# Expert loads in another order, the last sums turned as they are added, and a first block of the next layer that is not held

## The diff under test

The order of a group's loads is another: the second up matrix (`up`, 1) stands ahead of the gate matrices 0 and 1. The scatter uses banks 0, 1, 3 and 2 instead of 5, 6, 3 and 4; each of its four adds signals for itself, and the waits for the adds move from the gather and the turned hidden values to the first products of the next group. At the start of `fox0` TensorE transposes each pair of tiles as soon as its adds are done, waiting on constants of the adds' semaphore instead of on `moe_done`; ScalarE's and VectorE's parts are interleaved with the weight units, and the first token unit waits for each high and low pair by itself. SyncE no longer holds block 1 of `fox0` behind `moe_done`. The first half of block 0 signals another semaphore, for which the first two units wait alone. The last scaling of the final norm goes from VectorE to ScalarE.

```diff
 GATE_BUFFERS, UP_BUFFERS, DOWN_BUFFERS = (4, 5, 2, 3), (9, 6, 7, 8), (0, 1, 4, 5)
-ISSUES = (("gate", 2), ("gate", 3), ("up", 0), ("gate", 0), ("gate", 1), ("up", 1), ("up", 2), ("up", 3),
+ISSUES = (("gate", 2), ("gate", 3), ("up", 0), ("up", 1), ("gate", 0), ("gate", 1), ("up", 2), ("up", 3),
           ("down", 0), ("down", 1), ("down", 2), ("down", 3))
...
 X_BANKS = (6, 7, 4, 5)
+SCATTER_BANKS = (0, 1, 3, 2)
 X_GAIN = {"ssd": VCOL["norm_mix"], "fox0": FIRST_GAIN, "gla": VCOL["norm_w"] + 8, "gdn": VCOL["norm_w"] + 16, "fox1": VCOL["norm_w"] + 24}
...
 own = 32 + 16 * (NQ - 1) if b >= 2 else 64 + 16 * (NQ - 2) + 32
-return ssd_fills(b) + own + 32 * ((n - RING_BASE["fox0"]) // SLOTS + 1)
+first = 16 if b == (RING_BASE["fox0"] - RING_BASE["moe"]) % SLOTS else 0
+return ssd_fills(b) + own + 32 * ((n - RING_BASE["fox0"]) // SLOTS + 1) - first
...
     sp.wait_ge(*released(n - SLOTS))
-for dst, src in halves:
-    sp.dma_start(dst, src).then_inc(ready[i], 16)
+for h, (dst, src) in enumerate(halves):
+    sp.dma_start(dst, src).then_inc(s["columns_loaded"] if n == RING_BASE["fox0"] and h == 0 else ready[i], 16)
...
     load_small(late, s["late_loaded"])
-if l == "fox0" and i == 1:
-    sp.wait_ge(s["moe_done"], 1)
 if l == "ssd" and i == 0:
...
     act.wait_ge(s["columns_loaded"], 16)
+elif UNIT_BASE["fox0"] <= u < UNIT_BASE["fox0"] + 2:
+    act.wait_ge(s["columns_loaded"], 32)
 else:
...
         af(hn[:, t, :], x_res[:, t, :], ACT.Square, accum_out=ss[:, t:t + 1]).then_inc(s["ss_ready"], 1)
+    high(n + 4)
     small_high(name, w, cols)
-    high(n + 4)
+    high(n + 5)
     for t in range(NT):
...
         af(sqf[:, t * D:(t + 1) * D], vtm[:, t, :], ACT.Square, accum_out=ss[:, 8 + t:9 + t]).then_inc(s["ss_ready"], 1)
+    high(n + 6)
+    act.wait_ge(s["gained"], NT + 1)
+    for t in range(NT):
+        af(x_res[:, t, :], vtm[:, t, :], ACT.Copy, scale=ss[:, 4 + t:5 + t]).then_inc(s["x_ready"], 1)
 else:
...
 inverse_root(ss[:, 8:10], ss[:, 2:4], ss[:, 6:8])
+dve.wait_ge(s["x_ready"], X_BEFORE["fox0"])
 x = v.tensor_tensor(ss[:, 4:6], ss[:, 4:6], ss[:, 8:10], ALU.mult)
...
     link(v.tensor_scalar(ss[:, 2:4], ss[:, 0:2], 1.0 / D, EPS, ALU.mult, ALU.add))
-done = (s["rstd_ready"], ROOTS.index(name) + 1) if name in ROOTS else None
+done = (s["rstd_ready"], ROOTS.index(name) + 1) if name in ROOTS else (s["gained"], NT + 1)
 inverse_root(ss[:, 4:6], ss[:, 2:4], ss[:, 6:8], done)
...
         dst = x_res[:, t, n * BLK:(n + 1) * BLK]
-        x = v.tensor_tensor(dst, bank[[5, 6, 3, 4][k]][:], dst, ALU.add)
-    x.then_inc(s["moe_acc"], 1)
+        v.tensor_tensor(dst, bank[SCATTER_BANKS[k]][:], dst, ALU.add).then_inc(s["moe_acc"], 1)
...
 dve.sem_inc(s["moe_h"], 1)
-dve.sem_inc(s["moe_acc"], 1)
+for _ in range(4):
+    dve.sem_inc(s["moe_acc"], 1)
 select_tokens(0)
...
     v.tensor_tensor(vtm[:, t, :], x_res[:, t, :], rows[:].rearrange("p a b -> p (a b)"), ALU.mult).then_inc(s["gained"], 1)
+low(UNIT_BASE["fox0"] + 4)
 token_scale("final")
-low(UNIT_BASE["fox0"] + 4)
-dve.wait_ge(s["gained"], NT)
-for t in range(NT):
-    v.tensor_scalar(x_res[:, t, :], vtm[:, t, :], ss[:, 4 + t:5 + t], None, ALU.mult).then_inc(s["x_ready"], 1)
-dve.wait_ge(s["x_ready"], X_BEFORE["fox0"])
+low(UNIT_BASE["fox0"] + 6)
...
 if name == "fox0":
+    x_lows(name, (0,))
+    low(n + 1)
+    x_lows(name, (1,))
     low(n + 2)
-    x_lows(name, range(4))
+    x_lows(name, (2, 3))
     low(n + 3)
...
     pe.wait_ge(s["x_loaded"], 16 * (NT + 1))
-elif name == "fox0":
-    pe.wait_ge(s["moe_done"], 1)
 else:
...
 if name == "fox0":
-    turn_x(name, 0)
-    turn_x(name, 1)
+    turn_summed()
 if KINDS[name][0] == "tokens":
...
     for m in range(UNITS):
-        pe.wait_ge(s["x_low"], 4 * v + m + 1)
-        token_unit([bank[b + t][:] for t in range(NT)], n + m, m, True, True)
+        token_unit([bank[b + t][:] for t in range(NT)], n + m, m, True, True, 4 * v + m + 1, split=("x_high", "x_low"))
         if m == 0 and name != "fox0":
...
-def token_unit(banks, u, m, first, last, pair=None, ends=(0, KD - 1), between=None):
+def token_unit(banks, u, m, first, last, pair=None, ends=(0, KD - 1), between=None, split=("out_high", "out_low")):
...
     if pair is not None:
-        pe.wait_ge(s["out_high"], pair)
+        pe.wait_ge(s[split[0]], pair)
     pe.wait_ge(s["high_ready"], u + 1)
...
     if pair is not None:
-        pe.wait_ge(s["out_low"], pair)
+        pe.wait_ge(s[split[1]], pair)
     for dst, k, tt, j in spots:
...
 pe.wait_ge(s["moe_yd"], it + 1)
-pe.wait_ge(s["moe_xg"], g * 4 + 8)
 for k in range(4):
     t, n = k // 2, k % 2
-    mm(bank[[5, 6, 3, 4][k]][:], m_gt[:, t * P:(t + 1) * P], m_y[:, n, :],
+    mm(bank[SCATTER_BANKS[k]][:], m_gt[:, t * P:(t + 1) * P], m_y[:, n, :],
        start=True, stop=True).then_inc(s["moe_scat"], 1)
...
 pe.wait_ge(s["moe_h"], it + 1)
+pe.wait_ge(s["moe_acc"], it * 4 + 4)
 for j in range(0, STEPS_UP, 2):
     if j == STEPS_UP // 2 and first:
-        gather(0, 1, range(KD // 2, KD))
+        gather(0, range(KD // 2, KD))
     if j == STEPS_UP - 2:
-        gather(g + 1, it + 1)
+        gather(g + 1)
     quarters = first and j == 0
...
 pe.wait_ge(s["moe_h"], q + 1)
+pe.wait_ge(s["moe_acc"], q * 4 + 4)
 pe.wait_ge(s["moe_xg"], q * 4 + 4)
...
         turn_gates(q)
-        gather(q + 1, q + 1)
+        gather(q + 1)
     w = landed(what, buffers)
...
 with pe.Fori(1, passes) as p:
-    gather(p * (NQ + 1), p * NQ + 1)
+    gather(p * (NQ + 1))
...
             half_quad(q, p * NQ + q, p * (NQ + 1) + q, ov_slot, ov_used)
+    pe.wait_ge(s["moe_acc"], passes * (4 * NQ) + 4)
+
+def turn_summed():
+
+    for b in range(4):
+        for t in range(NT):
+            pe.wait_ge(s["moe_acc"], 4 * NQ + 2 * t + b // 2 + 1)
+            for j in (0, 1):
+                k = 2 * b + j
+                x = tr(b2(X_BANKS[b])[:, j, t * P:(t + 1) * P], x_res[:, t, k * P:(k + 1) * P], ident[:])
+        x.then_inc(s["x_turned"], 1)
```

More of the change, by code:

```diff
@@ L2697, in _, with gather @@
             x.then_inc(s["rt_rank"], 1)
-            def gather(g, acc, ks=range(KD)):
+            def gather(g, ks=range(KD)):
                 pe.wait_ge(s["moe_sel"], g + 1)
-                pe.wait_ge(s["moe_acc"], acc)
                 pe.wait_ge(s["hn_ready"], 2 * (max(ks) // 4) + 2)
@@ L2734, in turn_hidden @@
                 pe.wait_ge(s["moe_htc"], it + 2)
-                pe.wait_ge(s["moe_acc"], it + 1)
             def down(c, n, e, w):
@@ L2842, in first_slot @@
                 return halves_of(buffer(b))
-            gather(0, 1, range(KD // 2))
+            gather(0, range(KD // 2))
             half_quad(0, 0, 0, first_slot, s["ring_used"], True)
```

## What the kernel has to compute

```python
# experts: each token goes to 2 of 32 experts; w_gate, w_up: (32, 1024, 512), w_down: (32, 512, 1024)
def run_block(args):
    xb, e = args
    return (jax.nn.silu(xb @ w_gate[e]) * (xb @ w_up[e])) @ w_down[e]
out = zeros.at[row_token].add(ys * row_gate[:, None])
h = h + out
h = rmsnorm(h, final_norm)            # end of the first block

# the first of the four mixers, on the normed h
q, k, v, z, f_logit = jnp.split(rms_norm(h, norm_w[0]) @ w_in, ...)   # w_in: (1024, 4 * 1024 + 8)
```

## Where the time went without the edit

| | |
|---|---|
| time, median of 3 runs (1245.5 to 1249.12) | 1245.68 us |
| profiled execution: its own time | 1245.92 us |
| its span | 1244.1 us |
| busy: TensorE, VectorE, ScalarE | 1044.6, 644.6, 444.9 us |
| read from HBM | 312.52 MB |
| chain that ended last: TensorE, transfers, VectorE | 69%, 21%, 5% |

### One profiled run, no edit

One profiled execution on the slowest core, in us unless ns is written; L12 is line 12 of the kernel. 1 busy time (PEld: TensorE's weight loads), 2 busy tenths in 40 slices (PEclk: granted clock), 3 DMA queues, 4 the chain that ended last, 5 costly groups with the idle time before them and its releaser, 6 DMA issues.

```text
span 1244.1 us, 18883 instructions
## 1 busy us (share of the span) xinstructions
PE 1044.6 (84%) x7747; PEld 788.3 (63%) x7747; DVE 644.6 (52%) x1294; ACT 444.9 (36%) x697; POOL 8.3 (1%) x36
## 2 busy tenths in 40 slices
PE   8999989966466565656568999999999999999998
PEld 7999866622121212212124789898789989878896
DVE  6887588520101010101114777767577977666685
ACT  5554434300000000000003556546356663256563
POOL 1000000000000000000000000000000000000000
PEclk9999999998787877887789999999999999999999
DMA  9675347999999999999998973344424540057600
GB/s 299 176 255 203 136 153 267 370 389 428 429 428 429 428 427 429 429 429 428 428 424 293 290 241 136 136 157 159 159 93 173 169 109 3 1 142 224 210 1 34
DMA packets 85587, 314.63 MB, mean 253 GB/s; under 512 B 15491, under 2 KB 17786, under 8 KB 71946
## 3 DMA queue, kind: packets, MB, share of 16 engines
q1 hardware_dynamic: 82448, 310.77, 66.3%
q0 software_dynamic: 352, 2.11, 0.4%
q10 hardware_dynamic: 2714, 0.71, 0.3%
HBM read 312.52 MB, written 1.06 MB: 252 GB/s over the span
## 4 chain that ended last, share of the span: by engine, by line
PE 69%; DMA 21%; DVE 5%; ACT 3%; issue 2%; SPq 1%; DVEq 0%; ACTq 0%
DMA normed<-in_w_down 12%; PE bank L2417 8%; PE bank L2426 8%; PE bank L2421 8%; DMA normed<-in_w_gate 7%; PE bank L2721 6%; PE bank L2406 6%; PE bank L2399 6%; PE bank L2403 6%; PE bank L2739 6%; DMA spare<-in_w_up 2%; PE bank L2332 1%; PE bank L2308 1%; PE bank L2899 1%; DVE w_l L1322 1%
## 5 line engine op out<-in xcount | busy, mean ns | idle before, releaser
L1322 DVE TENSOR_TENSOR w_l<-ring,w_h 128x1024 fp32r<-128x1024 f32 x204 | 246.3, 1221 | 81.8 <-ACT w_h L764 80.7
L764 ACT ACTIVATE w_h<-ring 128x1024 fp32r<-128x1024 f32 x204 | 213.7, 1057 | 160.1 <-PE bank L2406 82.1
L2721 PE MATMUL bank<-cm 128*32 128x512 f32 x240 | 117.9, 664 | 82.6 <-DMA normed<-in_w_gate 72.5
L2417 PE MATMUL bank<-w_h,hnT_h 128*128 128x512 f32 x480 | 134.9, 403 | 6.3 <-ACT hnT_h L859 2.1
L2426 PE MATMUL bank<-w_l,hnT_h 128*128 128x512 f32 x480 | 129.4, 391 | 2.0 <-DVE w_l L1322 2.0
L2421 PE MATMUL bank<-w_h,hnT_l 128*128 128x512 f32 x480 | 128.8, 390 | 0.0
L2721 PEld LDWEIGHTS bank<-cm 128*32 128x32 f32 x240 | 26.9, 121 | 159.1 <-issue 159.0
L2739 PE MATMUL bank<-ring,cm 128*32 128x512 f32 x256 | 62.5, 703 | 65.4 <-DMA normed<-in_w_down 65.4
L2426 PEld LDWEIGHTS bank<-w_l,hnT_h 128*128 128x128 f32 x480 | 89.6, 188 | 22.8 <-DVE w_l L1322 3.8
L2417 PEld LDWEIGHTS bank<-w_h,hnT_h 128*128 128x128 f32 x480 | 86.5, 189 | 25.7 <-issue 3.9
L2421 PEld LDWEIGHTS bank<-w_h,hnT_l 128*128 128x128 f32 x480 | 90.1, 188 | 19.9
(11 more groups left out here) (449 smaller groups left out, 1655.3 us busy)
## 6 DMA issues: line engine op xcount, KB each, us to landing
spare<-in_w_up SPq DMA_DIRECT2D x21, 2048.0 KB, 22.9
ring<-in_fox_w_in SPq DMA_DIRECT2D x32, 1024.0 KB, 11.2
ring<-in_w_gate SPq DMA_DIRECT2D x14, 2048.0 KB, 28.7
ring<-in_w_down SPq DMA_DIRECT2D x12, 2048.0 KB, 33.8
ring<-in_w_in SPq DMA_DIRECT2D x21, 1024.0 KB, 10.9
cm<-in_w_up SPq DMA_DIRECT2D x7, 2048.0 KB, 26.7
cm<-in_w_gate SPq DMA_DIRECT2D x7, 2048.0 KB, 9.8
normed<-in_w_gate SPq DMA_DIRECT2D x7, 2048.0 KB, 14.1
```

The source lines that it names most:

```text
L764: af(part(w_h, u, width), w, ACT.Copy).then_inc(s["high_ready"], 1)
L1322: v.tensor_tensor(part(w_l, u, width), w, part(w_h, u, width).bitcast(F32), ALU.subtract).then_inc(s["low_ready"], 1)
L2417: mm(dst, hnT_h[:, k, tt], wh[:, j, :], start=(first and k == ends[0]), stop=False)
L2721: return mm(bank[a][CAP * e:CAP * (e + 1), :], m_xg[:, r, CAP * e:CAP * (e + 1)], w, start=(r == 0), stop=(r == KD - 1), tile_position=(0, ...
```

## Measured

Change in run time: +0.19%.

The kernel was slower, by a little: 1248.23 us median (22 runs, 1246.38 to 1254.66) against 1245.84 us of the kernel before (22 runs in the same sessions). The ratio is 1.0019, with a 95% interval of 1.001 to 1.0028. That is 2.4 us more, where the terms of the forecast add up to 2.9 us less. The profiled execution took 1246.38 us (span 1244.6 us), the quickest of the 22; the median lies 1.85 us above it, and no trace shows where that goes.

What follows compares the result with a forecast made beforehand. The expert stage was taken as bound by its weight stream, 428 to 429 GB/s. Terms +0.7 - 2.8 - 1.5 + 0.7 = -2.9 us, perhaps somewhat more, gave 1242.3 us, between 1239.3 and 1245.0.

Steps and rivals of the forecast that it cites:

- The gap in the weight stream filled, every later load 2.9 us earlier: Between the first two expert groups: a second up matrix fills the starved queue, so every later transfer lands 2.9 us earlier.
- Price of the new load order in the last group, +0.7 us: Last expert group: last gate matrix one place later, gate products start at 635.9, up products near 649.5, 0.7 us later.
- Transposes and parts pair by pair, -2.8 us: Handover to next layer: first projection product begins about 0.5 us after the last add instead of 3.3, 2.8 us less.
- Block 1 not held, -1.5 us: Start of next layer: ScalarE's 2.64 us wait for block 1's load goes, and with it TensorE's 1.51 us.
- Late parts on VectorE, +0.7 us: Handover: VectorE nearly full and TensorE earlier, so one or two low parts come late, about 0.7 us.
- The way to the other side: Hole in first group stays, last group 3.6 us late, VectorE adds 3 us of waits: about 1249.5 us; slower: 0.05.

## Afterwards

### Why the prediction was wrong

**The main cause, which the prediction did not see.** The change no longer holds the second weight block of the layer behind the experts. The prediction took this as pure gain, 1.5 us of a wait that goes. But between the experts' last products, the scatter, and the transposes that begin this layer TensorE's program jumps over unused code (for experts with more than 32 tokens), and there the queue view has a packet of code, 2.9% of the 16 transfer engines' time in a stretch of 2 us in which the weight loads took 94.5% in the changed kernel and 18.8% in the kernel before. In the kernel before, with the hold, these engines were busy for 0.35 of the microsecond from 672 us and for 0.09 of the next: the packet came 0.9 us after the first scatter product (672.75 - 671.83), and with the hold put back into the changed kernel it came 0.9 us after it too (674.25 - 673.37). In the changed kernel it came 6.4 us after it (677.75 - 671.31), and TensorE, with all its inputs ready, stood still for 4.60 us after the last add: the hole. In the three traces with such a hole TensorE started 2.4 to 2.6 us after its packet (680.32 - 677.75, 680.80 - 678.25, 678.67 - 676.25).

Four runs show the cause from four sides. The hold removed alone from the kernel before opened the hole and took 1248.99 us, 1.0017 of the kernel before. The hold put back alone into the changed kernel closed the hole and took 1246.6 us, 0.9999. The unused code and its jump left out of the changed kernel's TensorE closed it in spite of full transfer engines and took 1241.66 us, 0.9961. The hold moved one block later left a hole of 1.74 us from the end of the scatter, where the changed kernel has 5.34 us, and took 1245.54 us, 0.9983. (The kernel before had a median of 1246.91 us in the sessions of these four.) So in these runs the hole stood only where both the unheld loads and the skipped code were there. What in the skipped code brings the packet, the jump or the place at which the code behind it lies, is not shown, since leaving the code out changes both.

The packet came 5.5 us later with the loads running than with the hold (6.4 against 0.9 us after the scatter began), and 3.4 us later in the kernel before with its hold removed (4.3 against 0.9). When it was asked for is not in the records, so how the 5.5 us divide between asking and moving stays open, and with it whether the packet had to wait its turn behind the loads.

**The gap in the weight stream filled, every later load 2.9 us earlier.** Right: 238 and 180 GB/s in the stretches at 264 and 268 us, between the first two expert groups, became 430 and 418, and the last group's gate products, which wait for the last gate matrix, began at 636.06, forecast 635.9.

**Price of the new load order in the last group, +0.7 us.** The last gate matrix now stands one place later in the queue, and the up products were to come 0.7 us later with it. Right in its mechanism (the up products follow the gate products without waiting for a load), too high in size. They were put at 649.5 and began at 648.37, because gate products, turning and gather took 12.3 us instead of 13.6: three of the sixteen steps of the gate products took 0.85 us, at a granted clock of 0.50, where six had before; at 1.00 a step took 0.43. The scatter began 0.52 us earlier than before instead of 0.7 later. From the issue of the second group's gate matrices, near 268 us, to the scatter, the four traces with the new order needed 403.2 to 404.3 us and the two with the old 403.7 to 404.1, so this part of the change is worth nothing measurable.

**Transposes and parts pair by pair, -2.8 us.** The transposes and the high and low parts at the handover were to be taken pair by pair, so that the first projection product comes sooner behind the last add. Right as a mechanism, hidden by the hole. With the jump left out the first product came 5.17 us after the first scatter product (677.61 - 672.44) against 7.68 us in the kernel before, 2.5 us less; with the hold put back it was 5.53 us, 2.15 less. In the changed kernel it was 12.14 us.

**Block 1 not held, -1.5 us.** This is the step that failed. The load's wait on ScalarE (2.64 us) and TensorE's 1.51 us behind it were to go, for nothing. That is right for the wait alone: from the first product to a mark well inside the layer (its first transposes of query heads) the changed kernel took 49.95 us against 51.80 before, 1.85 us less, and with the jump left out 50.49, 1.31 less. What is wrong is that nothing was put against it: the hole and the slow transposes behind it cost 7.0 us at the first product (12.14 us behind the scatter, against 5.17 with the jump left out).

**Late parts on VectorE, +0.7 us.** VectorE was to be late with one or two low parts. Too high: in the trace with the jump left out TensorE waited once for them, 0.18 us. There the three terms of the handover, -2.8 - 1.5 + 0.7 = -3.6 us, stand against -3.8 us from the first scatter product to the mark (55.66 against 59.48).

**The sum.** The terms add up to -2.9 us, which from 1245.68 us gives 1242.8; the forecast of 1242.3 us takes another half a microsecond for TensorE waiting less behind block 1, for which no term stands.

**The way to the other side.** The prediction named an unfilled gap in the stream and a crowded VectorE as the road to a slower kernel, of 1249.5 us. Neither came about, so that the measured 1248.23 us lies near it is chance. The time left the stated range, 1239.3 to 1245.0 us, by 3.2 us; with the jump left out, and the rest of the change in place, it lay in the range, at 1241.66 us.

### What to carry to other kernels

In this kernel the weight queue, kept full across a jump of TensorE's program over an optional part, went with 4.60 us in which TensorE stood still with every input ready. The sign was idle time put down to "issue" on the chain right behind the jump, with a late packet in the queue view's row `q8 instruction` (677.75 us, 2.6 us ahead of the first transpose). So before a hold on a load that looks like waste is taken out, look in the queue view for what else moved on the idle transfer engines. The program without the jump kept the gains of the change (1241.66 us); a hold one block later kept part of them (1245.54 us, against 1246.91 us of the kernel before in the same sessions). Whether the jump costs the kernel before anything was not run.

### What the runs showed of the hardware that was not expected

- TensorE stood still for 4.60 us with its inputs ready, while weight loads kept the transfer engines full (0.92 to 1.03 busy from 675 to 680 us), and one packet of 0.02 MB of code came in that time, at 677.75. From the packet to the first transpose 2.4 to 2.6 us passed in each of three traces, whether the packet came 3.0, 4.3 or 6.4 us after the first scatter product.
- The long idle time cost twice here: after 5.34 us of it the granted clock was 0.50 for the stretch from 680 to 682 us, and the 16 transposes took 3.37 us instead of 1.97. After the 1.74 us of the kernel with the later hold the clock was 1.00 from 678 to 680 us and they took 1.97 us.
- The effect of the hold is graded in the changed kernel: TensorE's idle time between scatter and transposes was next to nothing with block 1 held (677.04 to 677.18), 1.74 us with blocks from 2 on held, and 5.34 us with nothing held.
